# Convolution's tanh and closing product over two column blocks at once, repeated semaphore waits left out, and the order tables of all engines drawn anew

### Which function is being tuned?

```python
def causal_conv(u, hist, w):
    T = u.shape[1]
    up = jnp.concatenate([hist.astype(u.dtype), u], axis=1)
    y = up[:, 0:T] * w[0]
    for j in range(1, CONV_W):
        y = y + up[:, j:j + T] * w[j]
    return jax.nn.silu(y), up[:, -(CONV_W - 1):]

def ab_layer(h, ...):
    z = rms_norm(h, norm_g) @ w_in
    a_q, a_k, a_v, a_g, b_qkv, b_g, b_beta, b_alpha = split_cols(z, AB_WIDTHS)
    ...
    o_a = swa_prompt(q, k, v, sinks)
    ...
    c, new_hist = causal_conv(b_qkv, conv_hist, conv_w)
    bq, bk, bv = jnp.split(c, 3, axis=-1)
    ...
    o_b, s_new = gated_delta_rule(bq, bk, bv, beta, g, s0.astype(f32), chunk)
    ...
    y = h + jnp.concatenate([o_a, o_b], axis=-1) @ w_out

def pool_layer(h, ...):
    z = rms_norm(h, norm_g) @ w_in
    ...
    y = h + (mixed * jax.nn.silu(gate)) @ w_out
```

### What does the change do?

The tanh and the closing product of the convolution take the two blocks of a pair in one instruction each: 128x512 elements in place of twice 128x256, with one tanh buffer thp for a pair in place of two thv for a block each. The four yv buffers lie side by side. Every `e.wait_ge` becomes `on.wait_ge`, which leaves a wait out if its engine has already waited for that count or a higher one of the same semaphore. In most steps the order of the waits is another. The five order tables hold the same steps in another order (the CB steps are now pairs, and in one more wait PK of VectorE names dve_kv), with other PSUM banks. The start of the GpSimd table shows the manner:

```diff
+class Waits:
+    def __init__(self, e):
+        self.e = e
+        self.met = {}
+
+    def wait_ge(self, s, v):
+        if self.met.get(s.name, 0) < v:
+            self.met[s.name] = v
+            self.e.wait_ge(s, v)
...
+    def n_pair(u, c, p):
+        return 2 * n_grp(u, c) + p + 1
...
-        yv = [EA[:, 4008 + 256 * i:4264 + 256 * i] for i in range(3)] + [T("yv3", [128, 256])[:]]
-        thv = [EA[:, 4776 + 256 * i:5032 + 256 * i] for i in range(2)]
+        yv = [EA[:, 4008 + 256 * i:4264 + 256 * i] for i in range(4)]
+        thp = T("thp", [128, 512])
+
+        def pair_of(a, W):
+            return a.rearrange("p (b n) -> p b n", b=2)[:, :, 0:W]
+
+        def yv2(k):
+            return EA[:, 4008 + 256 * (k % 4):4520 + 256 * (k % 4)]
...
             def CA(u, c, b):
                 k = n_cv(u, c, b) - 1
                 if k > 3:
-                    e.wait_ge(dve_silu, k - 3)
+                    on.wait_ge(dve_silu, k // 2 - 1)
...
-            def CB(u, c, b):
-                k = n_cv(u, c, b) - 1; W = span(u)
-                e.wait_ge(dve_tap, n_tap(k))
-                if k > 1:
-                    e.wait_ge(dve_silu, k - 1)
-                e.activation(out=thv[k % 2][:, 0:W], in_=yv[k % 4][:, 0:W], func=AF.Tanh, scale=0.5).then_inc(act_th)
+            def CB(u, c, p):
+                k = n_cv(u, c, 2 * p) - 1; n = n_pair(u, c, p); W = span(u)
+                if n > 1:
+                    on.wait_ge(dve_silu, n - 1)
+                on.wait_ge(dve_tap, n_tap(k + 1))
+                e.activation(out=pair_of(thp[:], W), in_=pair_of(yv2(k), W), func=AF.Tanh, scale=0.5).then_inc(act_th)
...
-            def CB(u, c, b):
-                k = n_cv(u, c, b) - 1; W = span(u)
-                e.wait_ge(act_th, k + 1)
-                if b == 0 and u > 1 and n_raw(u, c) > 1:
-                    e.wait_ge(st_raw[n_raw(u, c) % 2], 16 * (n_raw(u, c) // 2))
-                th, y = thv[k % 2][:, 0:W], yv[k % 4][:, 0:W]
-                e.scalar_tensor_tensor(out=conv_out(u, c)[:, b, 0:W], in0=th, scalar=1.0, in1=y, op0=ALU.add, op1=ALU.mult).then_inc(dve_silu)
+            def CB(u, c, p):
+                k = n_cv(u, c, 2 * p) - 1; W = span(u)
+                if p == 0 and u > 1 and n_raw(u, c) > 1:
+                    on.wait_ge(st_raw[n_raw(u, c) % 2], 16 * (n_raw(u, c) // 2))
+                on.wait_ge(act_th, n_pair(u, c, p))
+                e.scalar_tensor_tensor(out=conv_out(u, c)[:, 2 * p:2 * p + 2, 0:W], in0=pair_of(thp[:], W), scalar=1.0, in1=pair_of(yv2(k), W), op0=ALU.add, op1=ALU.mult).then_inc(dve_silu)
...
             def LR(u, m):
                 b, = home["LR", u, m]
+                take(b)
                 if m == 2:
-                    e.wait_ge(dve_X1, u + 1)
+                    on.wait_ge(dve_X1, u + 1)
                 else:
-                    e.wait_ge(act_X, n_x(u, m // 2))
-                take(b)
+                    on.wait_ge(act_X, n_x(u, m // 2))
...
 ORDER_POOL = """
-LD.7 LD.5 LD.6 LD.2 LD.0 LD.1 LD.3 NA.0 NA.1 NA.2 LD.8 LD.9 HO.0.0 PK.0 PK.1 HO.0.1 LD.4 LD.10 HA.2 PK.2 LD.11 NA.3 MZ DY3.0
...
+LD.1 LD.7 NA.0 LD.2 LD.0 LD.5 LD.6 LD.3 LD.8 NA.1 LD.4 LD.9 NA.2 HO.0.0 PK.0 HO.0.1 LD.10 PK.1 PK.2 MZ NA.3 HO.0.2 LD.11 KD.0.0
```

More of the change, by code:

```diff
@@ L54 @@
[L54 to L58, removed]
@@ new lines @@
+AS.0.0.3:1 G.0.0:6 DY2.0:5 AS.0.0.4:7 AS.0.1.0:3 AS.0.1.1:0 AS.0.1.2:4 AS.0.1.3:1 G.0.1:7 NB.3:5 AV.0.0:6 AS.0.1.4:3 G.1.0:0
+DG.0.0:6 PC.1.2.1:4 PC.1.2.2:1 AV.0.1:3 DV.0:5 AT.1:6 PC.1.2.3:3 AS.1.0.0:6 AS.1.1.0:5 AT.2:2 NB.4:4 DK.0.0:65 AV.1.0:1 PQ.3:3
+PK.3:4 L1.0:7 PC.2.0.0:6 PC.2.0.1:5 PC.2.0.2:1 LR.0.2:7 PC.2.0.3:2 PC.2.1.0:7 PQ.4:6 LX.0.2:53 PK.4:4 LR.0.4:5 LX.0.4:35 AV.1.1:3
+LR.0.8:1 AS.2.0.0:5 PC.2.1.1:2 AS.2.0.1:0 LX.0.8:33 DT.1.0:1 AC.0:3 DW.0.0:5 PC.2.1.2:0 DT.1.1:7 AV.2.0:2 G.2.0:1 PC.2.1.3:6
@@ new lines @@
+AS.2.1.0:4 AS.2.1.1:7 DY2.1:0 AT.3:6 PC.2.2.0:3 PC.2.2.1:2 PC.2.2.2:0 G.1.1:1 SW:47 DV.1:5 DG.1.0:4 SK.0:7 G.2.1:5 AS.3.0.0:6
+AS.3.0.1:7 NB.5:3 SK.1:2 DG.1.1:4 NB.6:2 PC.2.2.3:6 DK.1.0:37 DK.1.1:42 SO:3 AC.1:7 PQ.5:4 PK.5:2 AV.2.1:0 L1.1:6 AS.3.1.0:3
+AS.3.1.1:0 LR.1.2:6 SK.2:3 LX.1.2:07 AV.3.0:6 AT.4:0 LR.1.4:3 PQ.6:7 LX.1.4:63 PC.3.0.0:4 LR.1.8:2 SK.3:1 PC.3.0.1:6 PC.3.0.2:3
+LX.1.8:12 LR.1.16:0 PC.3.0.3:1 AS.4.0.0:2 AS.4.0.1:5 PK.6:0 PC.3.1.0:4 LX.1.16:62 LR.1.32:6 AV.3.1:3 PC.3.1.1:2 PC.3.1.2:1
@@ new lines @@
+DY2.3:2 PQ.10:3 AT.8:1 DG.3.0:7 PC.5.1.2:2 PC.5.1.3:1 AS.8.0.0:0 AS.8.0.1:6 AS.8.1.0:4 AC.6:7 DG.3.1:0 DK.3.0:67 AV.7.1:4
+AS.8.1.1:2 DK.3.1:10 DV.3:2 AT.9:4 G.7.1:6 SA.2.1:71 L1.3:4 AS.9.0.0:0 AV.8.0:2 AS.9.0.1:7 LR.3.2:1 PC.5.2.0:4 SB.2.1:05
+AS.9.1.0:7 LX.3.2:21 PC.5.2.1:7 LR.3.4:2 G.8.1:6 NB.11:1 LX.3.4:05 G.9.0:2 NB.12:0 AV.8.1:5 AS.9.1.1:1 LR.3.8:4 PC.5.2.2:7
+PC.5.2.3:5 LX.3.8:14 LR.3.16:0 PK.10:1 AC.7:4 LX.3.16:07 AV.9.0:5 LR.3.32:0 PC.6.0.0:7 AV.9.1:5 LX.3.32:60 PC.6.0.1:4 PC.6.0.2:6
+AC.8:5 LC1.3:0 AT.10:3 PQ.11:1 LC2.3:2 PC.6.0.3:0 PC.6.1.0:5 DW.3.0:3 DT.4.0:2 PK.11:7 DW.3.1:4 AS.10.0.0:3 PC.6.1.1:6 PC.6.1.2:0
@@ new lines @@
+G.10.0:2 DT.4.1:4 PQ.12:3 PC.6.1.3:5 AS.10.0.1:6 AS.10.1.0:4 AS.10.1.1:2 G.9.1:6 G.10.1:1 PC.6.2.0:7 AV.10.0:0 AT.11:4 DY2.4:5
+NB.13:2 NB.14:0 PC.6.2.1:4 PC.6.2.2:5 PC.6.2.3:2 AS.11.0.0:0 AS.11.0.1:6 AS.11.1.0:1 PK.12:0 DG.4.0:6 PQ.13:1 DG.4.1:7 G.11.0:4
+DK.4.0:67 DK.4.1:52 PC.7.0.0:6 PC.7.0.1:7 AS.11.1.1:5 AC.9:2 AV.10.1:3 PK.13:0 L1.4:2 AT.12:5 PC.7.0.2:3 PC.7.0.3:2 AS.12.0.0:5
+LR.4.2:6 AC.10:7 AS.12.0.1:5 LX.4.2:67 AV.11.0:6 PC.7.1.0:7 PC.7.1.1:5 LR.4.4:6 AS.12.1.0:3 PQ.14:2 LX.4.4:61 AS.12.1.1:0
@@ new lines @@
+PC.7.1.2:3 LR.4.8:6 AV.11.1:1 PC.7.1.3:7 PC.7.2.0:5 PC.7.2.1:6 LX.4.8:01 PK.14:4 LR.4.16:0 G.12.0:1 LX.4.16:03 G.11.1:7 AT.13:0
+PC.7.2.2:3 DV.4:5 PC.7.2.3:6 G.12.1:0 AV.12.0:5 O.0.1:2 NB.15:4 NB.16:3 AS.13.0.0:6 O.1.0:1 AS.13.0.1:4 OC.1.1:6 AS.13.1.0:3
+PC.8.0.0:2 AC.11:1 PC.8.0.1:4 AV.12.1:3 PQ.15:5 PK.15:6 PC.8.0.2:1 PC.8.0.3:7 PQ.16:2 AS.13.1.1:4 G.13.0:3 SA.3.0:04 PC.8.1.0:1
+AV.13.0:7 O.1.1:0 SB.3.0:56 PC.8.1.1:3 PK.16:7 AT.14:4 G.14.0:5 AC.12:6 OC.2.0:4 O.2.0:1 AV.13.1:3 G.13.1:4 PC.8.1.2:6 PC.8.1.3:3
@@ new lines @@
+AS.14.0.0:5 AS.14.0.1:0 PC.8.2.0:2 AS.14.1.0:5 PC.8.2.1:7 AS.14.1.1:0 O.2.1:5 SA.3.1:63 AT.15:0 G.14.1:4 AC.13:6 SB.3.1:27
+OC.2.1:0 LR.4.32:3 G.15.0:6 PC.8.2.2:2 LX.4.32:71 AV.14.0:3 G.16.0:0 LC1.4:5 PC.8.2.3:7 AS.15.0.0:3 AS.15.0.1:1 LC2.4:4 DT.5.0:5
+AS.15.1.0:6 AS.15.1.1:3 AT.16:1 AV.14.1:4 AV.15.0:2 G.15.1:7 DT.5.1:6 DW.4.0:3 DW.4.1:4 AV.15.1:2 O.3.0:1 AC.14:5 AS.16.0.0:3
+AS.16.0.1:2 AS.16.1.0:5 SA.4.0:61 O.3.1:4 AV.16.0:3 OC.3.0:2 G.16.1:1 AS.16.1.1:5 SB.4.0:03 DY2.5:2 O.4.0:6 DG.5.0:0 AV.16.1:3
@@ new lines @@
+EM.1.0:5 DG.6.0:2 SA.5.0:16 EM.1.1:0 EG.2.1:4 DG.6.1:3 EP.2.0:1 SB.5.0:50 EO.1.0:7 DK.6.0:23 DK.6.1:65 E2.3:0 O.8.0:1 SA.5.1:72
+L1.6:3 EP.2.1:6 EO.1.1:5 LR.6.2:0 EU.3.0:6 EM.2.0:7 LX.6.2:30 SB.5.1:42 EG.3.0:5 EM.2.1:3 O.8.1:0 LR.6.4:4 EO.2.0:2 LX.6.4:76
+EG.3.1:1 OC.5.0:3 LR.6.8:4 EO.2.1:7 EU.3.1:6 E2.4:3 LX.6.8:25 O.9.0:4 EP.3.0:6 EP.3.1:2 DV.6:3 LR.6.16:5 EU.4.0:7 LX.6.16:06
+EG.4.0:2 LR.6.32:5 EM.3.0:3 EU.4.1:0 EM.3.1:6 O.9.1:5 LX.6.32:31 E2.5:6 EG.4.1:7 LC1.6:4 DT.7.0:3 DT.7.1:1 OC.5.1:6 LC2.6:0
@@ new lines @@
+EU.5.0:2 DW.6.0:4 DW.6.1:0 EO.3.0:6 EO.3.1:3 EU.5.1:1 EG.5.0:4 DY2.7:0 SA.6.0:63 O.10.0:2 EP.4.0:0 DG.7.0:7 O.10.1:6 EP.4.1:5
+DG.7.1:4 SB.6.0:07 EM.4.0:3 E2.6:2 EG.5.1:0 DK.7.0:75 EM.4.1:2 EU.6.0:6 SA.6.1:31 EG.6.0:4 DK.7.1:23 SB.6.1:67 EO.4.0:5 L1.7:0
+EO.4.1:2 LR.7.2:3 EP.5.0:1 OC.6.0:6 DV.7:7 LX.7.2:03 EU.6.1:1 EP.5.1:6 O.11.0:0 LR.7.4:3 EM.5.0:7 EM.5.1:5 EG.6.1:2 LX.7.4:64
+EO.5.0:3 EO.5.1:7 LR.7.8:5 O.11.1:6 E2.7:4 LX.7.8:31 EP.6.0:0 DT.8.0:7 LR.7.16:5 EU.7.0:6 OC.6.1:3 LX.7.16:41 EG.7.0:0 LR.7.32:5
@@ new lines @@
+EG.7.1:3 LX.7.32:42 O.12.0:1 LC1.7:5 EP.6.1:6 E2.8:4 EP.7.0:2 O.12.1:1 DT.8.1:5 LC2.7:4 EU.7.1:0 EM.6.0:1 EM.6.1:4 DW.7.0:6
+EU.8.0:0 DW.7.1:2 EO.6.0:1 EO.6.1:4 EP.7.1:7 EG.8.0:5 EM.7.0:1 SA.7.0:43 EM.7.1:6 DY2.8:7 EU.8.1:4 EG.8.1:0 SB.7.0:71 EP.8.0:6
+EO.7.0:3 DG.8.0:7 EP.8.1:1 E2.9:4 EO.7.1:2 DG.8.1:6 EM.8.0:4 SA.7.1:13 EU.9.0:2 EM.8.1:5 DK.8.0:14 EU.9.1:0 EG.9.0:5 SB.7.1:76
+EO.8.0:1 DK.8.1:43 EO.8.1:7 OC.7.0:6 L1.8:4 E2.10:3 EG.9.1:2 DV.8:0 LR.8.2:6 EU.10.0:3 LX.8.2:41 EP.9.0:7 O.13.0:6 EG.10.0:5
@@ new lines @@
+LR.8.4:2 O.13.1:6 OC.7.1:4 EU.10.1:1 LX.8.4:07 O.14.0:2 LR.8.8:4 EP.9.1:6 EP.10.0:0 EM.9.0:7 LX.8.8:31 EM.9.1:4 E2.11:6 EG.10.1:3
+LR.8.16:7 O.14.1:1 EP.10.1:0 LX.8.16:46 EO.9.0:2 EO.9.1:7 EU.11.0:4 LR.8.32:6 EU.11.1:0 LX.8.32:53 EM.10.0:2 EM.10.1:7 LC1.8:6
+EG.11.0:5 EP.11.0:3 LC2.8:2 EO.10.0:4 EO.10.1:0 DW.8.0:7 DW.8.1:6 EM.11.0:1 E2.12:3 SA.8.0:24 EG.11.1:0 SB.8.0:76 EU.12.0:2
+SA.8.1:34 EU.12.1:7 SB.8.1:65 EG.12.0:2 EP.11.1:3 OC.8.0:4 EG.12.1:6 EM.11.1:5 EP.12.0:7 O.15.0:3 O.15.1:4 EO.11.0:0 OC.8.1:1
@@ new lines @@
+EP.12.1:7 E2.13:5 EO.11.1:3 EU.13.0:2 EU.13.1:4 EP.13.0:1 EM.12.0:7 O.16.0:5 EP.13.1:0 EM.12.1:6 O.16.1:3 EO.12.0:2 EO.12.1:4
+E2.14:7 EM.13.0:6 EG.13.0:5 EG.13.1:3 EM.13.1:1 EU.14.0:0 EU.14.1:2 EO.13.0:4 EG.14.0:7 E2.15:5 EO.13.1:3 EU.15.0:6 EP.14.0:1
```

(53 more changed lines are left out.)

935 lines of the change are left out of this document (424 added, 511 removed).

### What does the profiler show before the change?

The page is one execution under the profiler, slowest core; times in us unless marked ns, Lnnn a source line. Parts: engine busy times, 40 slices in busy tenths (PEclk is TensorE's granted clock), DMA queues, the critical chain, the costliest instruction groups (busy, mean ns, idle before and its releaser), DMA issues.

```text
span 795.4 us, 25799 instructions; the slowest of 8 cores (785.9 to 795.4 us)
## 1 busy us (share of the span) xinstructions
PE 698.0 (88%) x8611; PEld 496.8 (62%) x8611; DVE 566.3 (71%) x1336; ACT 484.3 (61%) x983; POOL 227.7 (29%) x290
## 2 busy tenths in 40 slices
PE   0758787888878998989999889999999999999976
...
DVE  1294896988888999799998855666776376556534
ACT  3256765577876888866668746636755556364431
...
PEclk9886997999999999999999989999999999999999
...
GB/s 165 202 184 66 71 42 113 68 174 58 26 185 76 78 89 116 15 55 29 90 200 186 160 170 133 124 164 161 114 82 107 108 134 95 114 109 104 115 58 79
DMA packets 40260, 87.82 MB, mean 110 GB/s; under 512 B 7551, under 2 KB 12927, under 8 KB 38470
## 3 DMA queue, kind: packets, MB, share of 16 engines
...
## 4 chain that ended last, share of the span: by engine, by line
PE 59%; DMA 12%; issue 10%; DVE 10%; ACT 6%; POOL 1%; SPq 1%; DVEq 0%; ACTq 0%; POOLq 0%
PE psb L618 16%; PE psb L613 11%; PE psb L643 8%; PE psb L966 5%; DMA hd<-t_hx 4%; DMA t_Wab<-wab 3%; DVE t_EA L1350 2%; DMA t_EA<-hd 2%; PE psb L815 2%; PE psb L1031 2%; PE psb L830 1%; DMA yp<-t_EA 1%; DVE t_EA L1358 1%; PE psb L700 1%; PE psb L835 1%
## 5 line engine op out<-in xcount | busy, mean ns | idle before, releaser
L643 PE MATMUL psb<-t_EA,t_Wab 128*128 128x259 bf16 x768 | 104.8, 288 | 8.3 <-DVE t_EA L1350 3.4
L1350 DVE SCALAR_TENSOR_TENSOR t_EA<-psb,t_par,t_EA 128x256 f32<-128x256 f32 x216 | 93.7, 473 | 5.2 <-ACT t_EA L1101 5.0
L643 PEld LDWEIGHTS psb<-t_EA,t_Wab 128*128 128x128 bf16 x768 | 75.5, 103 | 29.5 <-issue 13.6
L618 PE MATMUL psb<-t_Wab,t_EA 128*128 128x512 bf16 (+3 forms) x408 | 84.2, 353 | 7.8 <-DMA t_Wab<-wab 5.3
L613 PE MATMUL psb<-t_EA,t_Wab 128*128 128x128 bf16 (+1 forms) x1088 | 69.2, 224 | 5.8 <-issue 2.3
L613 PEld LDWEIGHTS psb<-t_EA,t_Wab 128*128 128x128 bf16 x1088 | 65.3, 101 | 9.3 <-issue 8.2
L618 PE MATMUL psb<-t_Wab,t_xb 128*128 128x512 bf16 (+1 forms) x272 | 65.9, 387 | 1.2 <-DVE t_DT L1604 1.2
L613 PE MATMUL psb<-t_xb,t_Wab 128*128 128x128 bf16 (+1 forms) x1088 | 64.2, 218 | 1.1 <-DVE t_DT L1604 1.1
L618 PEld LDWEIGHTS psb<-t_Wab,t_EA 128*128 128x128 bf16 (+1 forms) x408 | 39.0, 101 | 41.4 <-issue 13.2
L613 PEld LDWEIGHTS psb<-t_xb,t_Wab 128*128 128x128 bf16 x1088 | 60.3, 98 | 3.0 <-issue 1.5
L1149 ACT ACTIVATE t_EA<-psb,t_negM 128x512 bf16<-128x512 f32 (+2 forms) x72 | 45.7, 656 | 25.4 <-PE psb L701 19.8
...
## 6 DMA issues: line engine op xcount, KB each, us to landing
...
```

What stands on the lines that cost most here:

```text
L618: i = e.matmul(bank[b][0:NT, 0:n], lhsT=xT[:, k, 0:NT], rhs=W[:, k, 0:n], start=(k == 0), stop=(k == 7))
L643: i = e.matmul(bank[b][:, 0:259], lhsT=WC(c)[:, j, k, :], rhs=XT[u % 2][:, k, :], start=(k == 0), stop=(k == 7))
L1350: e.scalar_tensor_tensor(out=yv[k % 4], in0=bank[bk][:, r:r + 256], scalar=w, in1=yv[k % 4], op0=ALU.mult, op1=ALU.add).then_inc(dve_tap)
```

### What were the times without the change?

| | before |
|---|---|
| time, median of 3 (lowest to highest) | 797.66 us (796.8 to 799.89) |
| the profiled execution: time / span of its slowest core | 797.07 us / 795.4 us |
| spans of the 8 cores | 785.9 to 795.4 us |
| granted TensorE clock of the cores (1 is 2.4 GHz) | 0.958 to 0.974 |
| busy of PE / DVE / ACT / POOL | 698.0 / 566.3 / 484.3 / 227.7 us |
| chain that ended last: PE / DMA / issue / DVE / ACT | 59 / 12 / 10 / 10 / 6% |
| the weight load early in the chain | 7.31 us to 33.50 us |
| a ScalarE tanh of 128x512 f32 from PSUM (L1308), mean | 581 ns |

### What happened to the run time?

The kernel now needs 1.3% less time.

The changed kernel took 786.9 us (median of 4, 784.92 to 791.39) beside 797.23 us for the kernel before (median of 4, 794.81 to 799.89). The ratio is 0.9865 with a 95% interval from 0.9825 to 0.9904: 1.35% faster, some 10 us.

A forecast was written before the change was run, and what follows sets the result against it. TensorE was taken to bound the kernel, with VectorE nearly level between 100 and 400 us. Gains of 4 us (pair), 2.5 us (waits) and 2 us (tables) sum to 8.5 us, giving 789 us, range 778 to 799 us.

The forecast's parts named there:

- the one for the tables: Five order tables, mainly at the start where GpSimd issues first-weight blocks ahead of its memsets, and in the rest: 2 us.
- the one for the waits: Dropped and reordered waits shorten issue, 10% of the chain (some 80 us); a thirtieth of it, 2.5 us.
- the one for the pair: Convolution, 100 to 400 us: half of VectorE's saving from paired instructions was counted as reaching the end, 4 us.
- The pair's saving on VectorE: Closing product: one 128x512 at 665 ns replaces two at 415 ns, saving 165 ns; 48 pairs save 7.9 us.
- The tanh's saving: Convolution's tanh on ScalarE: one 128x512 at 581 ns replaces two at 416 ns; 48 x 251 ns = 12 us.
- The other side: Single buffer ties each tanh to the product before; TensorE waits 24 times, 0.4 us each: about 806 us; slower by over 0.5%: 0.12.

### Why was the prediction right, and where its terms were off?

Forecast were 789 us and a gain of 8.5 us from four terms; measured were 786.9 us and about 10 us (ratio 0.9865, 0.9825 to 0.9904). Direction, place (the convolution) and total were right. The single terms were less so: the one for the tables was too small, the one for the waits had nothing behind it, and the one for the pair is not fixed by the runs. These errors stood against each other, so that the total came out some 2 us from the measured time is in part luck.

**The main cause.** The gain arises in the convolution's stage, where TensorE and VectorE are level, and it has two causes, each worth several microseconds. One is the cheaper pair: with the old order of work, putting two 128x256 instructions in place of each 128x512 one moved the time from 0.9931 to 1.0019 of the kernel before, 7 us (the intervals leave 3 to 11 us, and the medians of the same executions are 4.4 us apart). The other is the new order of the engines' lists with its PSUM banks: with the split instructions, it moved the time from 1.0019 to 0.9917, 8 us (4 to 12 us by the intervals). Together they give 0.9865, and 0.9891 in a second timing, where their sum would be 0.983; whether they overlap a little or add up in full the intervals do not settle. When the projection ends, the changed kernel is 10.5 us ahead of the kernel before, and at the end of the span 9.9 us (medians of 8 cores), so the stages behind keep the lead and add nothing.

**The pair's saving on VectorE: right.** Said was that a product of 128x512 saves 165 ns against two of 128x256, 7.9 us in all. The product took 683 ns in the median against 2 x 415 ns, so 147 ns, 7.1 us for 48 pairs. The 665 ns said for a product of 128x512 was the mean of a group of 34 that holds two smaller instructions; the 32 of that size took 681 ns, from which 149 ns would have come out:

```profile
L1613 DVE SCALAR_TENSOR_TENSOR t_EA<-t_tg,psb 128x512 bf16<-128x512 f32 x32 | 21.6, 681 | 11.0 <-ACT t_tg L1308 10.7
...
L1308 ACT ACTIVATE t_tg<-psb 128x512 f32<-128x512 f32 x32 | 18.9, 594 | 11.4 <-PE psb L613 11.3
```

VectorE's busy time fell by 7.0 us when the split pairs were joined in the old order (565.0 to 558.0 us, medians of 8 cores). The medians say that a product has a part that does not grow with its size: 683 - 415 = 268 ns for 256 elements more leave 147 ns. The Trainium skill, VectorE: DVE Perf Modes, section "The TRN2 errata", says that instructions with a source in SBUF cost a fixed time more each, and the two medians agree with a fixed part. An estimate by the formula that this section of the Trainium skill has for an fp32 tensor_tensor add gives 691 and 424 ns for 512 and 256 elements; the product here is a scalar_tensor_tensor and took 683 and 415 ns.

**The tanh's saving: somewhat too large.** Said were 251 ns for each pair, from a tanh of 128x512 that reads PSUM (581 ns). That figure too is the mean of a group with two smaller instructions; alone those of 128x512 took 594 ns (the second line above). The pair's tanh reads SBUF and took 631 ns; it saves 2 x 416 - 631 = 201 ns, 9.6 us in all. ScalarE's busy time fell by less when the split pairs were joined in the old order, 482.9 to 478.0 us (medians of 8 cores), since two short ones back to back partly overlap: 96 of 414 ns would be 39.7 us, and they were busy 34.7 us. The Trainium skill, VectorE: DVE Perf Modes, has in the section "The TRN2 errata" a higher fixed cost for ScalarE from SBUF than from PSUM; the two rows agree in direction, 631 - 594 = 37 ns.

**How much of the saving reaches the end: half was said, 4 us, and the runs do not fix it.** In the old order it is 7 us by the ratios and 4.4 us by the medians, of the 7.0 us by which VectorE's busy time fell: between half and all. In the new order it is 2 to 4 us by the kernel as changed (0.9917 against 0.9865 and 0.9891, timed in different calls) and 7 us by the variant with all waits written out (0.9826, same call). The half that was said was not read from a row that could carry it. The one wait that was named for it, of the projection's matmuls for VectorE's taps, was 3.4 us before and is 0.7 us changed. The two causes meet in another, of VectorE's taps for ScalarE's first tap: 5.7 us before, 3.3 us changed. With one tanh buffer and the old order it was larger, 11.8 us with split instructions and 9.9 us with pairs. So a part of what the new order wins beside these two variants is a wait that the single buffer had brought in.

**The waits that are left out: this step failed.** Said were 2.5 us, a thirtieth of the chain's issue time. With all 1,373 wait instructions put back, the kernel measured 0.9826 (0.9757 to 0.9895) of the kernel before, no slower than without them (0.9865 and 0.9891; the intervals leave room for some 2 us), and issue held 9% of the chain. The waits that are dropped are already met when they are reached. That is why a share of "issue" was the wrong base for the term. What the new sequence of waits within a step is worth was not tried by itself; with old order and split pairs, thinning, new sequence, the single tanh buffer and the counting by pairs together measured 1.0019 (0.9986 to 1.0052), so a gain of one can hide a cost of another.

**The tables: too small, and put in the wrong place.** Said were 2 us, at the start above all. They are worth 8 us with split pairs, and with the pair 3 to 5 us (0.9931 against 0.9865 and 0.9891) or 8 us (against the 0.9826 with all waits written out). The first 50 us, where weights are loaded, gained next to nothing: 200 to 205 weight loads on the eight cores there, and 197 to 205 before. The first 5 us come between 50 and 100 us, with VectorE busy 40.3 us instead of 35.2 on the slowest cores, and more follows up to 400 us.

**The other side: the single tanh buffer.** The prediction feared 806 us from the wait of each tanh for the product before it and from 24 waits of TensorE of 0.4 us each; these would be 9.6 us on 797.7, so 807. The wait of the tanh is real in the old order: ScalarE idled 14.3 us before the pair's tanh for the product's release, against 6.9 us with two buffers in the kernel before, and even so the kernel with pairs and the old order was faster than the kernel before (0.9931). In the new order the same wait is 0.9 us. So what one buffer costs depends on where the product stands in VectorE's list.

**TensorE's clock** moved with the order and not with the pair, and it is the rival that stays inside the order's 8 us. The mean granted clock of the 8 cores was 0.958 to 0.974 in the kernel before and in those with the old order, split or paired, and 0.969 to 0.983 with the new one, split or paired. From 50 to 100 us it rose from 0.70 to 0.80 before to 0.86 to 0.90, with TensorE busy 38.6 instead of 36.0 us on the slowest cores. Such a mean is time at 2.4 GHz mixed with time at 1.2 GHz. On the six cores of each trace that have all 8,611 matmuls TensorE was busy 692.9 us before and 688.8 us changed (medians), 4 us less for the same matmuls. An upper bound as an estimate: medians of 0.967 and 0.9765 over spans of 790 and 780 us are 52 and 37 us at 1.2 GHz, and 15 us less at half speed are worth 7.5 us if TensorE has work all that time. So some 4 to 7.5 of the 10 us may reach the time by way of the clock. No run changed the clock alone, so this share is a reading and not shown.

**What stays open:** which steps of the new order carry its gain. With the new order for the first 100 us and the old one behind it the kernel measured 1.0058, slower than with the old order throughout (0.9931), and VectorE was busy 31.7 us of 50 in the stretch behind the seam, against 39.1 us with the old order. New banks with the old order were not tried, nor the new order with two tanh buffers.
